# Attention scores of two heads from the two row halves of the array, with unpadded queries

**Profile.** One profiled execution on the slowest core, in us unless ns is written; L12 is line 12 of the kernel. 1 busy time (PEld: TensorE's weight loads), 2 busy tenths in 40 slices (PEclk: granted clock), 3 DMA queues, 4 the chain that ended last, 5 costly groups with the idle time before them and its releaser, 6 DMA issues.

```text
span 1256.7 us, 18812 instructions; the slowest of 8 cores (1233.2 to 1256.7 us)
## 1 busy us (share of the span) xinstructions
PE 1108.0 (88%) x5552; PEld 519.3 (41%) x5552; DVE 578.3 (46%) x1159; ACT 648.9 (52%) x1416; POOL 103.7 (8%) x126
## 2 busy tenths in 40 slices
PE   3989889878999987897799999899889989989996
PEld 1544444334444433343344444344344434444442
DVE  4556574556551222736555310463654426265302
ACT  2456575766663543566566354566766614243301
POOL 1001011000000100000001100101000101101100
PEclk9999899989999998998899999999999989999998
DMA  9926879365759778773577867887277799959991
GB/s 209 187 45 103 158 103 165 51 93 102 101 69 132 110 121 177 144 111 49 94 115 106 133 101 110 160 173 120 26 160 100 106 161 152 156 81 203 156 145 67
DMA packets 124833, 152.55 MB, mean 121 GB/s; under 512 B 3264, under 2 KB 115136, under 8 KB 124608
## 3 DMA queue, kind: packets, MB, share of 16 engines
q0 software_dynamic: 115232, 117.46, 65.6%
q1 hardware_dynamic: 9072, 33.56, 8.2%
q10 hardware_dynamic: 432, 0.32, 0.1%
HBM read 260.40 MB, written 8.39 MB: 214 GB/s over the span
## 4 chain that ended last, share of the span: by engine, by line
PE 64%; ACT 11%; DMA 9%; issue 8%; DVE 7%; ACTq 0%; DVEq 0%; POOL 0%; POOLq 0%
PE bank L642 63%; DMA wsl<-w_out 5%; DMA wsl<-w_mq 2%; ACT pt L907 2%; DMA wsl<-w_in 2%; ACT arena L852 2%; ACT junk L938 1%; PE bank L652 1%; ACT rd L915 1%; ACT rd L914 1%; DVE pt L1143 1%; ACT rd L917 1%; DVE xres L1187 1%; DVE y L1154 1%; DVE y L1155 1%
## 5 line engine op out<-in xcount | busy, mean ns | idle before, releaser
L642 PE MATMUL bank<-actT,wsl 128*128 128x512 bf16 x1312 | 317.8, 392 | 13.2 <-DMA wsl<-w_in 6.0
L907 ACT ACTIVATE pt<-bank,biasI 128x512 bf16<-128x512 f32 (+3 forms) x288 | 166.7, 629 | 122.8 <-PE bank L642 122.7
L642 PE MATMUL bank<-wsl,arena 128*128 128x512 bf16 x848 | 198.1, 383 | 0.0
L642 PEld LDWEIGHTS bank<-actT,wsl 128*128 128x128 bf16 x1312 | 128.7, 100 | 164.4 <-issue 32.7
L642 PE MATMUL bank<-wsl,actT 128*128 128x512 bf16 x672 | 165.2, 393 | 20.5 <-DMA wsl<-w_out 14.2
L1203 DVE TENSOR_TENSOR arena<-f32p 128x512 bf16<-128x512 f32 x128 | 87.5, 690 | 110.1 <-ACT f32p L971 110.1
L971 ACT ACTIVATE f32p<-bank 128x512 f32<-128x512 f32 x128 | 75.7, 597 | 101.6 <-PE bank L642 100.0
L642 PEld LDWEIGHTS bank<-wsl,arena 128*128 128x128 bf16 x848 | 83.2, 99 | 98.4 <-issue 3.6
L642 PEld LDWEIGHTS bank<-wsl,actT 128*128 128x128 bf16 x672 | 66.0, 100 | 100.1 <-issue 33.2
L907 ACT ACTIVATE pt<-bank,small 128x512 bf16<-128x512 f32 (+1 forms) x192 | 90.3, 523 | 19.5 <-PE bank L642 19.5
L642 PE MATMUL bank<-pt,fv 128*128 128x512 bf16 (+3 forms) x288 | 81.7, 355 | 15.9 <-DVE pt L1143 11.6
(11 more groups left out here) (160 smaller groups left out, 1243.1 us busy)
## 6 DMA issues: line engine op xcount, KB each, us to landing
wsl<-w_ff POOLq DMA_DIRECT2D x51, 1024.0 KB, 10.7
wsl<-w_in POOLq DMA_DIRECT2D x15, 1024.0 KB, 11.6
arena<-x SPq DMA_DIRECT2D x16, 512.0 KB, 8.1
wsl<-w_out POOLq DMA_DIRECT2D x7, 1024.0 KB, 12.3
xres<-x SPq DMA_DIRECT2D x12, 512.0 KB, 14.0
wsl<-w_mq POOLq DMA_DIRECT2D x6, 1024.0 KB, 14.8
wsl<-w_mo POOLq DMA_DIRECT2D x6, 1024.0 KB, 13.4
out<-xres SPq DMA_DIRECT2D x12, 512.0 KB, 7.9
```

What stands on the lines that cost most here:

```text
L642: inst = eng.matmul(out, lhsT=l, rhs=r, start=(first and i == 0), stop=(last and i == len(pairs) - 1))
L907: eng.activation(out=pt_of(u)[:, n0:n1], in_=bank_of(u)[:, n0:n1], func=AF.Exp, bias=bias, scale=1.0).then_inc(s["ac_ex"], 1)
```

**Old kernel.**

| | us |
|---|---|
| time, median of 3 runs | 1257.12 |
| the three runs | 1254.53, 1257.12, 1261.85 |
| span of the profiled execution, slowest core | 1256.7 |
| spans of the eight cores | 1233.2 to 1256.7 |
| TensorE matmul busy | 1108.0 (88%), 5552 matmuls |
| ScalarE busy | 648.9 (52%) |
| VectorE busy | 578.3 (46%) |
| TensorE weight load busy | 519.3 (41%) |
| mean granted TensorE clock, median core of each die | 0.965 and 0.970 of full |

**Computes.**

```python
proj = h @ w_in                     # fq fk fv (8 heads x 64), gates, cq ck cv (8 heads x 64)
# forgetting attention ("fox"), causal, c = cumsum(log_sigmoid(gate)):
logits = q @ k.T / 8 + c[t] - c[s]
# chunked attention ("chk"): own chunk of 64 and the 8 chunks before it, bias by relative position:
logits = q @ k.T / 8 + bias
p = softmax(logits); o = p @ v
x = x + rmsnorm(concat(rmsnorm(o_fox), rmsnorm(o_chk)) @ w_out)
x = x + rmsnorm(cross_attention(rmsnorm(x), rmsnorm(mem)))
x = x + rmsnorm(square(relu(rmsnorm(x) @ w_ff1)) @ w_ff2)
```

**Change tried.** The query tile has 4 slices of 512 columns instead of 8 in use (its size stays), each with both heads in its two row halves and no zero rows. A score matmul reads 64 rows of keys and 64 of queries: rows 0 to 63 for head e = 0, rows 64 to 127 for e = 1. A projected query tile is moved out of its bank by one instruction over 128 partitions instead of two over 64. The two zeroing memsets, their semaphore and the waits for it go. The order of the units is the same.

```diff
         def sa(u):
             ...
-            pe.wait_ge(s_zero, 1)
             pe.wait_ge(s[T["ev"][q]], n[T["ev"][q], q])
             pe.wait_ge(s[T["ev"][kr]], n[T["ev"][kr], kr])
             b = take_bank(u)
             n0, n1 = attn_cols(I, kind, j)
+            rows = slice(64 * e, 64 * e + 64)
             if kind == "fox":
-                kap, qap = fkT[:, m, j * 128:(j + 1) * 128], qz[:, 2 * m + e, n0:n1]
+                kap = fkT[rows, m, j * 128:(j + 1) * 128]
             else:
                 js = j % 8
-                kap, qap = ckT[:, m, js * 128:(js + 1) * 128], qz[:, 2 * m + e, n0:n1]
-            mm(b[:, n0:n1], [(kap, qap)]).then_inc(s["pe_s"], 1)
+                kap = ckT[rows, m, js * 128:(js + 1) * 128]
+            mm(b[:, n0:n1], [(kap, qz[rows, m, n0:n1])]).then_inc(s["pe_s"], 1)
 ...
                 if name in ("fq", "cq"):
-                    act.wait_ge(s_zero, 1)
-                    eng.mul(out=qz[0:64, 2 * c, :], in_=b[0:64, :], mul=0.125)
-                    eng.mul(out=qz[64:128, 2 * c + 1, :], in_=b[64:128, :], mul=0.125).then_inc(s["ac_ev"], 1)
+                    eng.mul(out=qz[:, c, :], in_=b[:, :], mul=0.125).then_inc(s["ac_ev"], 1)
 ...
                 if name in ("fq", "cq"):
-                    dve.wait_ge(s_zero, 1)
-                    eng.tensor_scalar(out=qz[0:64, 2 * c, :], in0=b[0:64, :], scalar1=0.125, scalar2=None, op0=ALU.mult)
-                    eng.tensor_scalar(out=qz[64:128, 2 * c + 1, :], in0=b[64:128, :], scalar1=0.125, scalar2=None,
-                                      op0=ALU.mult).then_inc(s["dv_ev"], 1)
+                    eng.tensor_scalar(out=qz[:, c, :], in0=b[:, :], scalar1=0.125, scalar2=None, op0=ALU.mult).then_inc(s["dv_ev"], 1)
 ...
-        eng.memset(qz[0:64, 1:8:2, :].bitcast(F32), 0.0)
-        eng.memset(qz[64:128, 0:8:2, :].bitcast(F32), 0.0).then_inc(s_zero, 1)
```

More of the change, by code:

```diff
@@ L1327, in build @@
     s_carry = es.enter_context(nc.semaphore("dv_carry"))
-    s_zero = es.enter_context(nc.semaphore("dv_zero"))
     with es:
```

**Effect.** Slower: a run takes 0.87% more time than it did.

The changed kernel takes 1267.82 us (median, 1267.43 to 1268.13) against 1256.51 us in the runs beside it: 1.0087 of before, 95% interval 1.0062 to 1.0113, so 11 us slower, 7 to 14 by the interval. The profiled execution took 1268.03 us, with a span of 1266.5 us.

What follows compares the result with a forecast made beforehand. The prediction took TensorE to set the pace in attention. From 1257 us it took off 21 us, 20 from overlapped scores and the rest from evacuations and memsets, giving 1236, shaded to 1238 us; range 1212 to 1274.

Steps and rivals of the forecast that it cites:

- TensorE sets the pace in attention; one matmul's columns are saved for each pair: Attention stretches: TensorE beats every 2.59 us without idle time; paired scores stream side by side, saving 44.5 us over 272 pairs.
- 0.05 us lost for each pair: Score pairs in attention: the second matmul hardly starts at once; an estimated 14 us lost, leaving 30 us of saving.
- strongest way to the other side: Array runs empty between 128-row and 64-row work, twice per pair: 87 us cost, ending at 1295 us; slower given 0.24.
- 2 us of shading: Forecast total: raised from 1236 to 1238 us for the risk that the array must run empty between row forms.
- The width of the pairs: Score pairs: 140 of 512 columns, 44 each of 384, 256 and 128, saving 30.2 + 7.1 + 4.8 + 2.4 us.
- A third of the saving lost to waits of TensorE: Near the diagonal: a shorter beat meets waits for masked exponentials more often; two thirds of 30 us kept, 20 us.
- 1 or 2 us from evacuations and memsets: Query evacuation on VectorE and ScalarE: 32 fewer instructions and two memsets gone, gaining 1 or 2 us.

**Why the prediction was wrong.**

The prediction was a faster kernel, 1238 us (range 1212 to 1274); the kernel got slower, 1267.82 against 1256.51 us. The main cause: each score pair now stands as an island of 64-row work among 128-row work, and every island costs TensorE some 208 ns in which nothing streams, 95 on entering, 103 on leaving and 10 behind. The overlap saves one matmul's columns, 216 ns at 512 columns and 54 at 128. 272 islands cost 56.6 us and the saved columns are 44.5.

- **TensorE sets the pace in attention; one matmul's columns are saved for each pair, 44.5 us.** Right for the columns: both scores start 3 ns apart, and with both heads put into the same row half, so that they can't overlap, a wide pair's step grew by 213 ns. The pace is less simple: putting those 44.5 us of columns back made the kernel only some 19 us slower than the change (1283.54 us, one run).
- **0.05 us lost for each pair, 14 us in all.** This is the step that failed. It was an estimate for the start of the second matmul, which costs 3 ns; the real loss is the change of form, 208 ns for each pair. The prediction named it as its strongest way to the other side (0.16 us a change, 87 us in all), but left all of it out of the sum but 2 us of shading. The size given there was also too high: 0.10 us a change. With that size the sum reads 44.5 - 56.6 = -12.1 us, a loss. The 0.16 us came from how far a matmul's record reaches past its beat, and that wasn't the cost. The two times given for this case don't follow from their terms either: 1257 + 87 - 44 is 1300 us and not 1295, and with half the loss it is 1257 us, where 1270 was given.
- **The width of the pairs.** The saving was summed by width but never held against a fixed cost. At 512 columns both are about equal: with only those 140 pairs changed the kernel took 1.0001 of before. Near the diagonal the saving is small: with only the 132 narrower pairs changed it took 1.0076 of before.
- **A third of the saving lost to waits of TensorE.** This wasn't put to the test, as no time was saved in attention: the idle time of TensorE is 142.9 us after and 141.7 before (mean of six cores). What the runs show is the other direction, that added TensorE time partly takes the place of waits: 128 single 64-row matmuls put into the MLP cost 26.8 us of steps and 17.6 us of time.
- **1 or 2 us from evacuations and memsets.** Too small: with the new query tiles and all scores over 128 rows the kernel took 1250.37 against 1253.81 us, 0.9968 of before (0.9951 to 0.9985), so 4 us.

The Trainium skill, TensorEngine Tiling (Array Packing), Key Properties, says that a change of tiling mode drains TensorE and that tiles run matmuls in parallel. This case's traces agree with both as far as they reach: a gap of 0.10 us between the streams at each change, and 3 ns between the starts of a pair. That the cost is the change and not the score pair was shown apart from attention: one 64-row matmul in each MLP group paid 209 ns, two in a row paid 208.

Two things stay open.

- **Some 5 us of the 11.** The three parts of the change, each run alone, multiply to 1.0001 x 1.0076 x 0.9968 = 1.0045 of before, 5.6 us, where the whole is at 1.0087 (1.0062 to 1.0113). The difference is about as large as the intervals of the four ratios allow together. The granted clock goes the same way: the mean over the cores is 0.960 or 0.961 in each of the four runs of the changed kernel, 0.965 to 0.968 in the runs with only part of the pairs on 64 rows, 0.968 to 0.970 with the new query tiles and all scores over 128 rows, and 0.963 to 0.971 in the 15 runs of the kernel before beside these. The 512-column matmuls recorded at over 480 ns ran at the lower of the two levels, 1.2 GHz; at 0.213 us lost by each, they cost the changed kernel 30.6 us on the median core and the kernel before 27.2, so 3.4 us more (an estimate from the profiled executions). Why its clock is lower wasn't tried.
- **What the 0.10 us is.** At a change of form the weight load isn't made ahead, and the streams have a gap. Whether TensorE waits there for the array to run empty, for the load, or for both, no run here separates.

**What to carry to other kernels.**

Running two 64-row matmuls in the two row halves does halve their time, but going into that form and back cost 0.21 us here, as much as one 512-column matmul at full clock. Count the islands of 64-row work, not the matmuls: an island among 128-row work has to save more than about 500 columns to gain (an estimate from 0.211 us, the 208 ns and the 3 between the two starts, at 0.216 us for 512 columns), and here a wide pair came out even and the others lost. Two 64-row matmuls in a row paid the change of form only once. Query tiles packed denser, with less to evacuate, took 4 us off by themselves, though here only the 64-row scores can use them with right results. An order of work that puts many 64-row pairs one behind the other is another case, and wasn't tried here.

**What the runs showed of the hardware.**

- In the records a 64-row load is 92 ns and a 128-row one 98 ns. Within a form a load starts one matmul ahead: 2 ns after the start of the matmul before among 128-row ones, 11 ns after it among 64-row ones of the same row half (the kernel with both heads in one half). At a change of form it starts 4 ns before its own matmul. What TensorE does in the 95 ns before that, no record shows.
- Matmul records reach past the stream (0.379 us for a beat of 0.216), so a gap of 0.1 us between streams appears in no idle time: busy time even rose by 12.8 us on the slowest core. The steps from start to start and the idle time of the weight loads show it.
- Added TensorE time is not all kernel time even with TensorE 88% busy: 44.5 us of columns put back cost some 19 us (one run), 26.8 us of changes of form cost 17.6.
